# A mixture-of-experts layer on one core: the scatter of expert rows, transposed, and its end section

**Profiler page.** The page is one execution under the profiler, slowest core; times in us unless marked ns, Lnnn a source line. Parts: engine busy times, 40 slices in busy tenths (PEclk is TensorE's granted clock), DMA queues, the critical chain, the costliest instruction groups (busy, mean ns, idle before and its releaser), DMA issues.

```text
span 1309.6 us, 23350 instructions
## 1 busy us (share of the span) xinstructions
PE 1173.8 (90%) x8688; PEld 564.8 (43%) x8691; DVE 379.7 (29%) x851; ACT 176.0 (13%) x334; POOL 73.4 (6%) x180
## 2 busy tenths in 40 slices
PE   5999999897889999998899998999777988988986
PEld 4655447544344345443344443544322334344332
DVE  0164214746321221231222121132221221222235
ACT  3112232022111101010111100010010000011101
POOL 1010001323000000000000000000000000000001
PEclk9999999888899999998999999999889999989999
DMA  9844635884379999999999999999999999999992
GB/s 369 332 169 165 240 130 194 249 305 144 134 321 426 410 424 411 426 428 426 427 426 425 426 425 426 426 385 429 424 427 429 425 424 426 426 425 428 425 424 91
DMA packets 62481, 467.36 MB, mean 357 GB/s; under 512 B 6538, under 2 KB 24910, under 8 KB 26730
## 3 DMA queue, kind: packets, MB, share of 16 engines
q1 hardware_dynamic: 59770, 461.86, 85.7%
q10 hardware_dynamic: 2288, 4.37, 1.1%
q0 software_dynamic: 384, 0.59, 0.2%
HBM read 459.78 MB, written 6.42 MB: 356 GB/s over the span
## 4 chain that ended last, share of the span: by engine, by line
PE 59%; DMA 34%; DVE 3%; issue 2%; POOL 1%; ACT 1%; SPq 0%; POOLq 0%; ACTq 0%; DVEq 0%
DMA mem<-in_w_up 33%; PE psum L1045 20%; PE psum L1093 9%; PE psum L679 6%; PE psum L1103 5%; PE psum L660 3%; PE psum L1005 3%; PE psum L864 2%; PE psum L535 2%; PE psum L683 2%; DMA mem<-in_mod_chunks 1%; PE psum L810 1%; PE psum L1055 1%; PE psum L1049 1%; PE psum L1111 0%
## 5 line engine op out<-in xcount | busy, mean ns | idle before, releaser
L1045 PE MATMUL psum<-mem 128*32 128x512 f32 (+2 forms) x2432 | 397.5, 624 | 76.0 <-DMA mem<-in_w_up 68.6
L1045 PEld LDWEIGHTS psum<-mem 128*32 128x32 f32 (+2 forms) x2432 | 127.2, 123 | 336.6 <-issue 209.6
L1093 PE MATMUL psum<-mem 128*32 128x512 f32 (+3 forms) x1024 | 207.8, 594 | 0.0
L2170 DVE TENSOR_SCALAR mem<-psum 128x256 f32<-128x256 f32 (+3 forms) x32 | 19.2, 601 | 550.2 <-PE psum L1049 550.2
L1103 PE MATMUL psum<-mem 128*128 128x512 f32 x360 | 143.1, 608 | 3.0 <-DVE mem L2171 2.2
L1093 PEld LDWEIGHTS psum<-mem 128*32 128x32 f32 (+3 forms) x1024 | 92.4, 127 | 88.3 <-issue 62.9
L2203 DVE TENSOR_TENSOR mem<-mem,psum 128x1024 f32<-128x1024 f32 (+1 forms) x90 | 94.1, 1045 | 95.8 <-PE psum L1103 95.8
L679 PE MATMUL psum<-mem 128*128 128x512 f32 x192 | 84.2, 595 | 0.0
L1005 PEld LDWEIGHTS psum<-mem 128*128 128x128 bf16 x2232 | 74.9, 99 | 19.2 <-issue 18.9
L1005 PE MATMUL psum<-mem 128*128 128x64 bf16 (+1 forms) x2232 | 78.6, 196 | 0.0
L1486 ACT ACTIVATE mem<-mem 128x256 f32<-128x256 f32 (+3 forms) x32 | 17.9, 560 | 450.5 <-DVE mem L2170 450.5
(11 more groups left out here) (277 smaller groups left out, 811.9 us busy)
## 6 DMA issues: line engine op xcount, KB each, us to landing
mem<-in_w_up SPq DMA_DIRECT2D x128, 2048.0 KB, 22.3
mem<-in_w_down SPq DMA_DIRECT2D x128, 1024.0 KB, 15.9
mem<-in_mod_chunks SPq DMA_DIRECT2D x12, 2048.0 KB, 12.2
mem<-in_in_chunks SPq DMA_DIRECT2D x8, 2048.0 KB, 9.9
mem<-in_out_chunks SPq DMA_DIRECT2D x2, 2048.0 KB, 9.9
mem<-in_x_prompt ACTq DMA_DIRECT2D x2, 1024.0 KB, 6.4
mem<-in_state_ret SPq DMA_DIRECT2D x4, 512.0 KB, 8.6
mem<-in_state_mlstm_c SPq DMA_DIRECT2D x4, 512.0 KB, 8.1
```

Of the source, the lines that this page charges most:

```text
L1045: last = pe.matmul(out, xg[:, 2 * c + h, cols], moving, start=(c + h == 0), stop=False)
L1093: last[c] = pe.matmul(psum[slots * q:slots * q + slots, 6 + u, :], turned, place(c, 2, D)[:, piece % 2, 512 * u:512 * u + 512], start=(j = ...
```

**Starting point.**

| what | value |
|---|---|
| time, median of 3 runs (lowest to highest) | 1307.36 us (1305.99 to 1307.82) |
| the profiled execution: its own time, its span | 1311.5 us, 1309.6 us |
| TensorE busy | 1173.8 us, 90% |
| VectorE, ScalarE busy | 379.7 us (29%), 176.0 us (13%) |
| transfers | 467.36 MB, mean 357 GB/s |
| chain that ended last | TensorE 59%, transfers 34%, VectorE 3% |
| scatter, L1103, on TensorE | 143.1 us, 360 passes of 128x512 |

**Task.**

```python
def moe(x, w_router, b_router, w_up, b_up, w_down, b_down):
    ...
    def expert(args):
        xe, e = args
        hu = xe @ w_up[e] + b_up[e]
        gate = jnp.minimum(hu[:, :D_FF], SWIGLU_LIMIT)
        lin = jnp.clip(hu[:, D_FF:], -SWIGLU_LIMIT, SWIGLU_LIMIT)
        glu = gate * jax.nn.sigmoid(SWIGLU_ALPHA * gate)
        return ((lin + 1.0) * glu) @ w_down[e] + b_down[e]
    ...
    out = jax.ops.segment_sum(y_sorted.astype(jnp.float32) * weights[:, None], tok, num_segments=T)

def layer(...):
    ...
    x = x + gt_f * moe(h2.reshape(B * T, D), ...).reshape(B, T, D)

y_prompt = rms_norm(xp, g_final); y_sample = rms_norm(xs, g_final)
```

**Change tried.** In `scatter` the operands change places: before, G was stationary and the expert's rows `yd` moved, 512 columns at a time, and the result lay with tokens on the partitions. Now a block of 128 features of `yd` is stationary and G moves (256 prompt or 64 sample columns), and the result and the sum, `sumT_p` and `sumT_s` in the memory of `acc`, lie with features on the partitions. The loop's addition on VectorE is unchanged in shape. Behind the loop `turn_sum` turns the sum back by products with the identity, into the accumulating banks that also take the scatter of the last two experts. The last expert's activations get a buffer (`actT_last`) and its down products banks (4 and 5) of their own; gating moves from the rows ahead of the product to the sum behind it; the order of products and of the final steps changes.

```diff
-        acc = yfin; o += 3072
+        acc = yfin; sumT_p = at(o, KD, SEQ); sumT_s = at(o + KD * SEQ, KD, NSEQ * TS); o += 3072
...
-        gfin = li; yd_gated = sg; yd_last_gated = gt_
+        gfin = li
         yd_last = at(2 * SLOT, 2, 512); G_last = at(2 * SLOT + D, NTOK)
+        actT_last = at(2 * SLOT + 2 * D, KD, 128)
...
-            def down(it, slots, meanwhile=None):
-
-                end = meanwhile is not None
+            def down(it, slots, end=False, acts=actT):
+
+                first = 4 if end else 6
...
-                    pe.matmul(psum[0:slots, 6 + u, :], bsel_down[:, 0:slots],
+                    pe.matmul(psum[0:slots, first + u, :], bsel_down[:, 0:slots],
...
-                    if end and j == pieces // 2:
-                        meanwhile()
...
 
-                for u in range(2):
-                    out = psum[:, (2, 0)[t] + u, :] if t < 2 else psum[64 * u:64 * u + 64, 3, :]
-                    last = pe.matmul(out, G[:, tok(t)], yd[:, u, :], start=True, stop=True)
+                for k in range(4 * t, 4 * t + 4) if t < 2 else range(KD):
+                    out = flat((2, 0)[t], D)[:, 256 * (k % 4):256 * (k % 4) + 256] if t < 2 else \
+                        psum[:, 3, 64 * k:64 * k + 64]
+                    last = pe.matmul(out, yd[:, k // 4, 128 * (k % 4):128 * (k % 4) + 128],
+                                     G[:, 0:SEQ] if t < 2 else G[:, SEQ:NTOK], start=True, stop=True)
                 last.then_inc(S("scattered"), 1)
 
             def turn_weights(n, bank):
...
-            def last_expert(its, count):
+            def last_expert(its, count, acts):
 
                 pe.wait_ge(S("G_ready"), its + 1)
                 pe.wait_ge(S("added"), 3 * its + CLEARED)
+                def turn_sum(t):
+
+                    for k in range(KD):
+                        if t < 2:
+                            out = flat((2, 6)[t], D)[:, 128 * k:128 * k + 128]
+                            part = sumT_p[:, k, tok(t)]
+                        else:
+                            out = psum[64 * (k // 4):64 * (k // 4) + 64, 0, 128 * (k % 4):128 * (k % 4) + 128]
+                            part = sumT_s[:, k, :]
+                        pe.matmul(out, part, ident, start=(k % 4 == 0), stop=False)
+
+                def samples(weights, u, rows, end):
+                    return pe.matmul(psum[64 * u:64 * u + 64, 0, :], weights[:, tok(2)], rows[:, u, :],
+                                     start=False, stop=end)
+
+                def prompt(t, weights, rows, end):
+                    for u in range(2):
+                        last = pe.matmul(psum[:, (2, 6)[t] + u, :], weights[:, tok(t)], rows[:, u, :],
+                                         start=False, stop=end)
+                    return last
+
                 turn_weights(its, 1)
-
-                def scatter_before():
-
-                    pe.wait_ge(S("G_ready"), its + 1)
-                    pe.wait_ge(S("y_copied"), its + 1)
-                    for u in range(2):
-                        pe.matmul(psum[64 * u:64 * u + 64, 0, :], G[:, tok(2)], yd[:, u, :], start=True, stop=False)
-                    pe.wait_ge(S("y_gated"), 2)
-                    for t in range(2):
-                        for u in range(2):
-                            pe.matmul(psum[:, 2 + 2 * t + u, :], G[:, tok(t)], yd_gated[:, u, :], start=True, stop=False)
-
+                turn_sum(2)
+                turn_sum(0)
+                by_size(pe, count, lambda slots: down(its - 1, slots, True, acts))
+                pe.wait_ge(S("G_ready"), its + 1)
                 pe.wait_ge(S("y_copied"), its + 1)
-                by_size(pe, count, lambda slots: down(its - 1, slots, scatter_before))
+                for u in range(2):
+                    samples(G, u, yd, False)
+                prompt(0, G, yd, False)
                 pe.wait_ge(S("G_ready"), its + 2)
-                for u in range(2):
-                    pe.wait_ge(S("y_copied"), its + 2 + u)
-                    last = pe.matmul(psum[64 * u:64 * u + 64, 0, :], G_last[:, tok(2)], yd_last[:, u, :], start=False, stop=True)
-                last.then_inc(S("last_scattered"), 1)
-                pe.wait_ge(S("y_gated"), 4)
-                for t in range(2):
-                    for u in range(2):
-                        last = pe.matmul(psum[:, 2 + 2 * t + u, :], G_last[:, tok(t)], yd_last_gated[:, u, :], start=False, stop=True)
-                    last.then_inc(S("last_scattered"), 1)
+                pe.wait_ge(S("y_copied"), its + 2)
+                samples(G_last, 0, yd_last, True)
+                pe.wait_ge(S("y_half_copied"), 1)
+                samples(G_last, 1, yd_last, True).then_inc(S("last_scattered"), 1)
+                prompt(0, G_last, yd_last, True).then_inc(S("last_scattered"), 1)
+                turn_sum(1)
+                prompt(1, G, yd, False)
+                prompt(1, G_last, yd_last, True).then_inc(S("last_scattered"), 1)
 
             pe.nop().then_inc(S("bsel_down_ready"), 1)
...
-                last_expert(NE, count_at(NE))
+                last_expert(NE, count_at(NE), actT_last)
...
-            def copy_turned(it, slots, down_before):
+            def copy_turned(it, slots, dst, behind_down=False):
                 n = 8 * slots
                 src = flat(4, n)
                 act.wait_ge(S("act_turned"), it + 1)
...
                 copy_weights(it)
-                by_size(act, count, lambda slots: copy_turned(it, slots, True))
+                by_size(act, count, lambda slots: copy_turned(it, slots, actT, True))
+                act.copy(yd.rearrange("p u n -> p (u n)"), flat(6, D)).then_inc(S("y_copied"), 1)
+
+            def down_before(it):
+
+                for c in range(DOWN):
+                    act.wait_ge(piece_done[UP + c], it)
+
+            def expert_usual_end(count):
+
+                by_size(act, count, lambda slots: sigmoid(NE - 1, slots))
+                act.wait_ge(S("gathered"), NE + 1)
+                act.nop().then_inc(S("xg_ready"), 1)
+                copy_weights(NE - 1)
+                by_size(act, count, lambda slots: copy_turned(NE - 1, slots, actT_last))
+                down_before(NE - 1)
                 act.copy(yd.rearrange("p u n -> p (u n)"), flat(6, D)).then_inc(S("y_copied"), 1)
 
             def last_expert(its):
 
                 act.wait_ge(S("Pg_turned"), its + 1)
                 act.copy(G_last, psum[:, 1, 0:NTOK]).then_inc(S("G_ready"), 1)
+                act.dma_start(gfin.rearrange("p u n -> p (u n)"), a["g_final"].partition_broadcast(128))\
+                    .then_inc(S("gfin_in"), 16)
                 for c in range(DOWN):
                     act.wait_ge(piece_done[c], its + 1)
-                act.copy(yd_last[:, 0, :], psum[:, 6, :]).then_inc(S("y_copied"), 1)
-                act.wait_ge(S("y_gated"), 3)
-                act.copy(yd_last[:, 1, :], psum[:, 7, :]).then_inc(S("y_copied"), 1)
-                act.dma_start(gfin.rearrange("p u n -> p (u n)"), a["g_final"].partition_broadcast(128))\
-                    .then_inc(S("gfin_in"), 16)
+                act.copy(yd_last[:, 0, :], psum[:, 4, :]).then_inc(S("y_copied"), 1)
                 for i, t in enumerate(LAST_ORDER):
                     act.wait_ge(S("x3_ready"), i + 1)
                     act.wait_ge(S("squares"), 9 + i)
...
+            by_size(act, count, lambda slots: copy_turned(0, slots, actT))
             act.nop().then_inc(S("y_copied"), 1)
-            with act.Fori(1, NE) as e:
+            with act.Fori(1, NE - 1) as e:
                 expert(0, e, e, count_at(e + 1), count_at(e + 2))
             most = act.value_load(counts_i[0:1, NE + 2:NE + 3], min_val=0, max_val=NTOK)
             with act.If(most <= BIG_BLOCK):
+                expert_usual_end(count_at(NE))
                 last_expert(NE)
             with act.Else():
+                expert(0, NE - 1, NE - 1, count_at(NE), count_at(NE + 1))
                 with act.Fori(1, ROUNDS) as r:
                     copy_gathered(r * (NE + 1), None)
...
-                finish_step(dve.tensor_copy(acc[0:64, 2, 512:D], acc[64:128, 2, 0:512]))
-                for t in LAST_ORDER:
-                    n = ROWS[t]
-                    gate = gateF_p if t < 2 else gateF_s[0:64]
-                    finish_step(TT(acc[0:n, t, :], acc[0:n, t, :], gate, ALU.mult))
-                    finish_step(TT(x2[0:n, t, :], x2[0:n, t, :], acc[0:n, t, :], ALU.add))
-                    if t == 0:
-                        dve.wait_ge(S("y_copied"), its + 1)
-                        for u in range(2):
-                            TT(yd_gated[:, u, :], yd[:, u, :], gateF_p[:, 512 * u:512 * u + 512], ALU.mult)\
-                                .then_inc(S("y_gated"), 1)
                 for c in range(DOWN):
                     dve.wait_ge(piece_done[c], its + 1)
-                TT(yd_last_gated[:, 1, :], psum[:, 7, :], gateF_p[:, 512:D], ALU.mult).then_inc(S("y_gated"), 1)
```

(43 more changed lines are left out.)

**Predicted.** Weight transfers and TensorE were taken to alternate as the loop's bound, with a TensorE chain behind the last weights. 1307.4 + 4 (loop) + 0.8 (scatter behind it) + 4.5 (end) was given as 1316.5; forecast 1315.5 us, range 1309 to 1323.

**Outcome.** Slower: a run takes 0.79% more time than it did.

The changed kernel took 1319.94 us, median of 4 runs (1317.39 to 1325.39), beside 1306.67 us (1304.06 to 1307.82) for the kernel before: ratio 1.0079 as recorded, 95% interval 1.0046 to 1.0111 (the two medians alone divide to 1.0102). In the later comparison of the experiments, on one chip, it took 1318.99 us against 1309.37 us, ratio 1.0068, 1.0046 to 1.0091. The medians differ by 13.3 and by 9.6 us; the slowdown is clear of the noise, and under 2%.

What follows compares the result with a forecast made beforehand.

Steps and rivals of the forecast that it cites:

- sixteen passes at 0.12 us: Sample part of the scatter: 16 passes, each loading 128 columns of float32 weights, about 1.8 us, 0.8 us more per expert.
- The prompt part keeps its time: Prompt part of the scatter: 4 products of 512 columns become 8 of 256, equal columns, so its 3.70 us stay.
- The loads of the weights set the pace of the sample part: Sample part of the scatter: if loading sets the pace, about 1.8 us instead of 1.01, 0.8 us more per expert.
- the strongest case for no slowdown: Float32 loads hide even behind 64 columns, sample part stays at 1.01 us, end turning half hidden: 1309 us; chance of same 0.13.
- Added TensorE work is paid only where TensorE is the bound: Expert loop: added TensorE work is free where weights set the time, paid where experts with many tokens fill TensorE.
- about five experts lie in stretches where that is paid: 4 us: Expert loop: 0.8 us more per expert, paid by about five experts where TensorE is full, 4 us in all.
- the two stretches that it names: Expert loop: TensorE filled for 29.05 and 28.88 us while transfers starve at 413 and 380 GB/s.
- net about 4.5 us: End behind the loop: turning the sum and a later VectorE pass, less a wait that goes, about 4.5 us more.
- turning the sum back by products with the identity: End, on TensorE: 3 x 16 passes at about 0.12 us, 5.5 us more.
- a VectorE pass: End: prompt gating moves behind the last product, so the last tile has two VectorE passes instead of one, 1.2 us more.
- a wait that goes: End: the wait for the previous expert's copies disappears, saving some 2 us.
- one more scatter behind the loop: Behind the loop: the dearer sample part of the scatter is paid once more, 0.8 us.

**Why the prediction was right, and where its terms were off.**

The forecast was slower, 1315.5 us with a range of 1309 to 1323; measured were 1319.94 us, 13.3 us over the kernel before, and 9.6 us over it in a later comparison on one chip. The direction and its cause were right; that the sum came so near is in part luck, since two terms missed in opposite directions. Its terms are also rounded down: they add up to 1316.7 us where 1316.5 stands, and sixteen passes at 0.12 us are 1.9 us, not 1.8. **The main cause of the slowdown is the sample part of the scatter in the loop.** Two products of 512 columns that ran side by side became eight products one behind the other, sixteen passes, each with a load of 128x128 float32 weights: 1.93 us per expert instead of 1.01. With that part alone put back the kernel took 1310.88 us where the changed one took 1318.99, a ratio to the kernel before of 1.0009 (0.9993 to 1.0025). With the new scatter alone, in the kernel before, it took 1315.31 us against 1309.37 us.

**The prompt part keeps its time.** The forecast said so, since four products of 512 columns and eight of 256 move the same number; measured were 3.70 us per expert before and 3.71 us after.

**The loads of the weights set the pace of the sample part.** The forecast took 0.12 us a pass from the turning of the activations and came to 1.8 us; measured were 1.93 us, 0.92 us more than before instead of 0.8. With half the columns moved the part still took 59.2 us over all experts, against 60.0; and float32 passes that also move 64 columns but load only 64 follow each other at 0.07 us, in the mixer of the kernel before. So the strongest case for no slowdown, loads that hide even behind 64 columns, did not come. The Trainium skill, "TensorE: Matmul & The Clock Gate", section "LDWEIGHTS (loading the stationary operand)", says that a load's time goes with its columns, about P / 1.2 ns for P columns. For 128 columns that makes an estimate of 107 ns; the trace's 0.12 us a pass lies a little above it, and its 0.07 us with 64 columns loaded goes the same way. No run changed the columns loaded in the scatter itself.

**Added TensorE work is paid only where TensorE is the bound.** This held. Counted from the first scatter, the landing of weights fell behind by 3.4, 5.4 and 7.1 us over the three stretches in which TensorE was full, and by nothing more in the 325 us behind them, where transfers ran at 426 GB/s before and after. In a second profile of the changed kernel it was 2.5, 4.6 and 6.2 us, and again nothing more.

**The step that was too small: "about five experts lie in stretches where that is paid: 4 us".** The loop lost 7.1 and 6.2 us in the two profiles of the changed kernel, the price of seven to eight experts. Before the change, 12 scatters lay on the chain of waits within the three stretches; at 0.92 us each they would have cost 11.0 us. Each stretch lost less than its count, and no run shows how the rest was absorbed. How the forecast came to five is not on record; the two stretches that it names are ones in which the transfers starved, at 413 and 380 GB/s. But a stretch in which the transfers just kept up, such as 646 to 765 us at 426 GB/s, had little to spare either: with 0.92 us more per expert it cost some 2 us (2.0 and 2.1 in the two profiles), and ended later.

**The step that was too large: "net about 4.5 us" for the new end.** The forecast added 5.5 us for turning the sum back by products with the identity and 1.2 us for a VectorE pass, took off 2 us for a wait that goes, and added 0.8 us for one more scatter behind the loop. Behind the last weights the changed kernel takes 51.1 us instead of 49.3. With the new scatter alone, and the old end, it is 50.1 us: 0.8 us are the scatter, as forecast, and the new end costs 0.8 to 1.0 us. Turning the sum cost what was forecast: 48 passes, 3.49 and 1.78 us on the chain beside 5.5. What was underrated is what the new end gives back. The chain of waits at the end of the kernel before, where L1093 and L1073 are down products and L1185 the last sample products:

```profile
1271.85 7.14 PE psum L1093 x31
...
1281.34 0.38 PE psum L1073
...
1293.59 0.59 ACT mem L1528
1294.19 0.14 issue
1294.32 1.76 PE psum L1185 x4
```

and of the changed kernel, where L1092 is the down products, L1177 turns the sum and the second L1180 is the last sample products:

```profile
1285.10 7.08 PE psum L1092 x32
...
1292.75 3.49 PE psum L1177 x32
1296.58 7.08 PE psum L1092 x32
1303.66 0.86 PE psum L1180 x4
1304.52 1.92 PE psum L1185 x4
1306.44 1.01 PE psum L1180 x4
...
1309.36 1.78 PE psum L1177 x16
```

- On TensorE, 3.4 us instead of 2. The last expert's down products follow those of the expert ahead at once, but for the turning, 1.8 us sooner; the copies of their result hide behind the scatter of the expert before, 0.8 us; the last sample products take 1.0 instead of 1.8 us, since they no longer wait for a second copy.
- Behind the last product the forecast added 1.2 us for one more VectorE pass. In fact 9.0 us follow that product, where 9.9 us did. The pass cost about 1.0 us more up to the squares, but the short GpSimd steps that follow them came out shorter, 1.7 us less from the end of the squares to the last scaling. The timeline of GpSimd at the end of the kernel before:

```profile
1301.27 1.10 POOL L1588 TENSOR_SCALAR mem<-mem 128x1 f32<-128x1 f32 x1 [0.44 <-ACT mem L1536]
1302.45 0.56 POOL L1589 TENSOR_TENSOR mem<-mem 128x1 f32<-128x1 f32 x1
1303.10 1.28 POOL L1588 TENSOR_SCALAR mem<-mem 128x1 f32<-128x1 f32 x1
1304.46 0.55 POOL L1589 TENSOR_TENSOR mem<-mem 128x1 f32<-128x1 f32 x1
```

and of the changed kernel:

```profile
1318.38 0.19 POOL L1617 TENSOR_SCALAR mem<-mem 128x1 f32<-128x1 f32 x1 [3.21 <-ACT mem L1563]
1318.65 0.55 POOL L1618 TENSOR_TENSOR mem<-mem 128x1 f32<-128x1 f32 x1
```

Before, the last tile's squares were ready at 1302.43 us, but GpSimd was still busy with the tile ahead, and its own first step then took 1.28 us. In the new order GpSimd is done with the tile ahead 3.2 us before, and the same step takes 0.19 us. That it meets no VectorE step is a near thing: the scaling of the tile ahead on VectorE ended at 1318.31 us, 0.07 us before it began.

The two errors nearly cancel: 9.3 us were forecast for loop and end together, and the two profiles show 7.1 + 1.8 = 8.9 and 6.2 + 1.7 = 7.9 us. Of the 14.0 us between the spans of the first profile and the kernel before, the other 5.1 lie ahead of the first scatter. The rest of the 9.6 and 13.3 us between medians isn't told apart by these runs: one execution differs from the next by several microseconds before the first scatter, which began between 408.4 and 418.7 us in six profiles.

**What to carry to other kernels.**

Equal columns are not equal time: when operands change places, count the loads of the stationary side as well, and look for a row of the same load with few columns. A product that used part of the array beside another loses its neighbour when it is turned round. Where transfers and TensorE alternate as the bound, multiply a price per step only by the steps that lie on the chain of waits, but count among them those stretches where the transfers merely keep up; even so the count is an upper bound (here 11.0 us for a loss of 6 to 7). In an end section, look at what the last tile waits for on the small engines before pricing an added pass.

**What the runs showed of the hardware.**

A GpSimd step of 128 single numbers took 0.19 us with VectorE idle and 1.28 us beside a VectorE step. The timeline of VectorE in the kernel before:

```profile
1301.05 1.27 DVE L2238 SCALAR_TENSOR_TENSOR mem<-mem 64x1024 f32<-64x1024 f32 x1
1303.05 1.29 DVE L2238 SCALAR_TENSOR_TENSOR mem<-mem 128x1024 f32<-128x1024 f32 x1 [0.73 <-POOL mem L1589]
```

The two long GpSimd steps, of 1.10 and 1.28 us, end at 1302.37 and 1304.38 us, the VectorE steps beside them at 1302.32 and 1304.34 us, so GpSimd ended each time just behind VectorE. The Trainium skill, "SBUF — State Buffer", section "SBUF: two separate sides", says that a VectorE operation with two inputs in SBUF and a GpSimd operation that reads SBUF exclude each other through a shared port for a whole instruction. The VectorE step here multiplies the rows with the gains, both in SBUF, and the trace agrees. No run isolated it. But the same GpSimd step for the sample rows, just before, was not held up beside a VectorE step that takes one of its inputs from PSUM (from 1298.78 to 1301.13 us):

```profile
1300.02 0.18 POOL L1588 TENSOR_SCALAR mem<-mem 64x1 f32<-64x1 f32 x1 [21.84 <-ACT mem L1536]
```

The other surprise was the start of the loop. In both profiles of the changed kernel one block of down products, ahead of the first scatter, took 16.0 us on the chain, and the clock granted to TensorE was 0.50, its lower level of 1.2 GHz, for 5 us of it: from 390 to 395 us in the first profile, from 385 to 390 us in the second. In the five microseconds ahead TensorE had been busy for 2.48 and 2.80 us. In the other four profiles the clock was 1.00 there and the block took 13.73 us, though with half the sample columns TensorE had been busy for only 2.32 us of the five ahead. The kernel with half the sample columns has the same code up to there as the changed one, so the code alone doesn't make the block slow. Whether the change makes it more likely, two slow profiles out of two, is not shown; the 2.3 us are part of neither the loop's loss nor the end's.
